# A hybrid encoder trunk with expert layers: the start addresses of the planned on-chip buffers

### What does this kernel compute?

```python
for l in range(DEPTH):                       # DEPTH = 2
    hn = rms_norm(h, norm_mix[l])
    z = hn @ w_in[l] + b_in[l]               # q, k, v, forget gates, conv, pool, 3 branch gates
    # forgetting attention (8 heads x 64), causal depthwise conv (31 taps), causal pooling
    m = g0 * y_att + g1 * y_conv + g2 * y_pool
    h = h + m @ w_out[l]
    hn = rms_norm(h, norm_ffn[l])
    if l % 2 == 0:
        h = h + (silu(hn @ w_ff_gate) * (hn @ w_ff_up)) @ w_ff_down
    else:                                     # top 2 of 8 experts, inner width 3584
        for e in range(8):
            h = h + combine[:, e:e+1] * ((silu(hn @ w_e_gate[e]) * (hn @ w_e_up[e])) @ w_e_down[e])
return h[:, N_META:]
```

### Which lines change?

Start and size of every planned buffer are rounded up to 512 bytes instead of 32.

```diff
-        base = -(-nc.sbuf_base // 32) * 32
+        LINE = 512
+        base = -(-nc.sbuf_base // LINE) * LINE
         top = {}
 
         def at(plan, name, shape, dt=F32, over=None):
 
             start = top.get(plan, base) if over is None else where[over]
             where[name] = start
-            top[plan] = max(top.get(plan, base), -(-(start + 4 * int(np.prod(shape[1:]))) // 32) * 32)
+            top[plan] = max(top.get(plan, base), -(-(start + 4 * int(np.prod(shape[1:]))) // LINE) * LINE)
             return nc.alloc_sbuf_tensor_at(name, shape, dt, offset=start)
```

### Where does the old version spend its time?

How to read it: one execution, slowest core, us unless ns; L and a number is a source line. 1 busy time by engine, 2 the same in 40 slices (tenths; PEclk the granted TensorE clock), 3 DMA queues, 4 the chain that set the end, 5 groups by cost and what they waited for, 6 DMA issues and landing times.

```text
span 1820.3 us, 26241 instructions
## 1 busy us (share of the span) xinstructions
PE 1756.1 (96%) x9882; PEld 1531.7 (84%) x9882; DVE 1372.5 (75%) x1330; ACT 1150.0 (63%) x1057; POOL 337.9 (19%) x130
## 2 busy tenths in 40 slices
PE   7989989999898998999999999999999999999997
PEld 6988979999898888888888888888888888888885
DVE  7963653450597365988888888888888888888887
ACT  4565443443445543777777777777777777777775
POOL 0335227778012520010000100101001001010010
PEclk9999989999999998999999999999999999999998
DMA  6532435554454236999999999999999999999994
GB/s 224 177 116 93 140 117 161 163 183 165 146 171 139 94 138 246 356 385 357 383 388 372 376 363 394 376 357 388 381 374 379 361 396 369 369 385 382 374 388 173
DMA packets 144254, 514.13 MB, mean 282 GB/s; under 512 B 8208, under 2 KB 81984, under 8 KB 95424
## 3 DMA queue, kind: packets, MB, share of 16 engines
q1 hardware_dynamic: 140208, 498.80, 73.0%
q0 software_dynamic: 3984, 14.45, 2.8%
HBM read 505.34 MB, written 7.88 MB: 282 GB/s over the span
## 4 chain that ended last, share of the span: by engine, by line
PE 91%; DVE 5%; ACT 2%; issue 1%; DMA 0%; POOL 0%; ACTq 0%; POOLq 0%; DVEq 0%
PE bank L1018 57%; PE bank L771 24%; PE bank L972 3%; PE bank L1063 2%; DVE bank L1489 1%; ACT w_hi L1117 1%; PE bank L881 1%; DVE w_lo L1362 1%; PE bank L786 1%; PE bank L904 1%; PE bank L905 1%; PE bank L814 0%; DVE gates L1584 0%; PE bank L1073 0%; DMA out_y<-ytok,slot_now 0%
## 5 line engine op out<-in xcount | busy, mean ns | idle before, releaser
L1702 DVE TENSOR_TENSOR w_lo<-raw,w_hi 128x2048 fp32r<-128x2048 f32 x381 | 867.3, 2290 | 117.7 <-ACT w_hi L1308 117.4
L1308 ACT ACTIVATE w_hi<-raw 128x2048 fp32r<-128x2048 f32 x378 | 727.8, 1925 | 212.6 <-PE bank L1018 212.6
L1018 PE MATMUL bank<-w_hi,xg_hi 128*128 128x512 f32 x1008 | 400.1, 397 | 1.2 <-DVE xg_lo L1709 1.2
L1018 PE MATMUL bank<-w_hi,xg_lo 128*128 128x512 f32 x1008 | 394.5, 391 | 0.0
L771 PE MATMUL bank<-hn_hi,w_hi 128*128 128x272 f32 (+1 forms) x1152 | 348.7, 303 | 22.8 <-DVE hn_lo L1386 8.6
L771 PE MATMUL bank<-hn_lo,w_hi 128*128 128x272 f32 (+1 forms) x1152 | 339.1, 294 | 0.0
L771 PE MATMUL bank<-hn_hi,w_lo 128*128 128x272 f32 (+1 forms) x1152 | 338.6, 294 | 0.0
L699 POOL TENSOR_TENSOR w_lo<-raw,w_hi 128x2048 fp32r<-128x2048 f32 (+1 forms) x53 | 240.2, 4552 | 240.4 <-ACT w_hi L1117 240.4
L1018 PE MATMUL bank<-w_lo,xg_hi 128*128 128x512 f32 x1008 | 272.0, 392 | 0.0
L771 PEld LDWEIGHTS bank<-hn_hi,w_hi 128*128 128x128 f32 x1152 | 225.5, 196 | 31.0 <-issue 19.3
L771 PEld LDWEIGHTS bank<-hn_lo,w_hi 128*128 128x128 f32 x1152 | 226.2, 196 | 0.5
(11 more groups left out here) (269 smaller groups left out, 1749.9 us busy)
## 6 DMA issues: line engine op xcount, KB each, us to landing
raw<-in_w_e SPq DMA_DIRECT2D x381, 1024.0 KB, 7.1
raw<-in_w_in SPq DMA_DIRECT2D x42, 1024.0 KB, 5.0
raw<-in_w_ff_gate SPq DMA_DIRECT2D x11, 1024.0 KB, 5.3
raw<-in_w_ff_up SPq DMA_DIRECT2D x11, 1024.0 KB, 5.3
raw<-in_w_ff_down SPq DMA_DIRECT2D x10, 1024.0 KB, 4.9
raw<-in_w_out SPq DMA_DIRECT2D x8, 1024.0 KB, 4.8
raw<-in_w_attn_o SPq DMA_DIRECT2D x4, 1024.0 KB, 5.0
fbm<-f_rows POOLq DMA_DIRECT2D x2, 1088.0 KB, 6.6
```

What stands on the lines that cost most here:

```text
L1018: mm = nc.tensor.matmul(bank[:, :], lhs, w[:, k, c:c + BANK], start=(first and n == 0), stop=(last and n == total - 1))
L1308: a_(w_hi[:, b % SPLIT, :], raw[:, b % RAW, :], ACT.Copy).then_inc(hi_ready, 1)
L1702: v.tensor_tensor(w_lo[:, b % SPLIT, :], raw[:, b % RAW, :], w_hi[:, b % SPLIT, :].bitcast(F32), ALU.subtract).then_inc(lo_ready, 1)
```

### What were the times without the change?

| | before |
|---|---|
| median of 3 runs | 1822.37 us (1821.16 to 1823.04) |
| the profiled execution, own time | 1822.11 us |
| its span | 1820.3 us |
| PE busy | 1756.1 us (96%) |
| DVE busy | 1372.5 us (75%) |
| ACT busy | 1150.0 us (63%) |
| POOL busy | 337.9 us (19%) |
| DMA | 514.13 MB, mean 282 GB/s |
| chain that ended last | PE 91%, DVE 5%, ACT 2% |

### What happened to the run time?

Change in run time: +0.77%.

The kernel after takes 1837.55 us (median of 4 runs, 1837.13 to 1837.99), beside 1822.7 us (1821.16 to 1824.77, 4 runs) before: a ratio of 1.0077 with a 95% interval of 1.0062 to 1.0092. It is slower by 15 us (0.8%), where no difference was forecast.

What follows compares the result with a forecast made beforehand. The prediction took the tensor engine's matmul stream to bound the kernel where the moved buffers are used most, the expert stage. Its terms summed as 0 - 0 + 0, leaving 1822.3 us, range 1819.5 to 1825.0.

Steps and rivals of the forecast that it cites:

- the matmul stream bounds the expert stage: Expert stage: tensor engine busy 1033.4 of 1040 us, so only shortening the matmuls or making them wait moves the end.
- the change adds no instruction and no byte: Whole kernel: the change only moves buffer starts, `raw` and those behind it by less than 512 bytes, and adds gaps.
- the mixers and the dense layer stay as they are: 100 to 400 us: PE busiest, 286.50 of 300 us; most tiles' 1088-byte rows lie off 512-byte lines whatever the start.
- The failed step: Expert matmuls: `w_hi` and `w_lo`, which feed most matmuls as moving operand, stay where they are; no effect counted.
- That term: The sum's entry for the expert-stage matmuls, put at 0.
- faster or slower transfers into `raw` come to nothing: Expert stage: transfers already wait 844.2 us for slots, so a faster landing only waits longer; gain 0.
- The way to a slower end that was named: Expert-stage subtraction on VectorE slows from 2.29 to 2.75 us, passing its slack by 0.11 us: cost 42 us, 1864 us.
- The chance of 0.10 for a slower end: Whole kernel: chance 0.10 of ending slower, beside 0.80 the same and 0.10 faster.

### Why was the prediction wrong?

The main cause: in the expert stage the pace of the matmuls depends on the distance, taken modulo 512 bytes, between the tile that the tensor engine streams and the tile that it loads as weights. The change moved the loaded tiles (`xg_hi`, `xg_lo`, `act_hi`, `act_lo`) by 192 bytes and left the streamed ones (`w_hi`, `w_lo`) where they were, so the distance went from 192 to 384 bytes. The mean step, from the start of one 512-column matmul to the start of the next, went from 229.0 to 232.4 ns; from the first to the last matmul of `w_hi` with `xg_hi` that is 14.6 us of the 15 us. With those four tiles moved and `raw` left in place the kernel took 1839.62 us; with `raw` and the other large buffers moved and those four put back, 1822.25 us. (Three small tables of the routing behind the four tiles went with them in both.)

- That the matmul stream bounds the expert stage: right. PE was busy for 1033.44 of 1040 us before and after, and 3.43 ns more a step, 15.1 us over 4390 steps, came out whole in the end: the span grew by 15.3 us.
- That the change adds no instruction and no byte, and that the mixers and the dense layer stay as they are: right. The first expert matmul starts at 727.9 us before and 728.0 us after.
- **The failed step: that the matmuls are left alone because `w_hi` and `w_lo` "are allocated apart and stay where they are".** They do stay. But a matmul has two operands in this memory, and the change moved the other one against them. The prediction had said that only what shortens the matmuls or makes them wait moves the end, and then its sum put nothing for the matmuls, without a reason beyond that sentence. That term measured +14.6 us.
- That faster or slower transfers into `raw` come to nothing: right. The transfers wait 858.4 us for slots instead of 844.2, and with `raw` on 512-byte lines and the four loaded tiles put back the time was 1822.25 us.
- The way to a slower end that was named, a subtraction slowed by `raw`, `w_hi` and `w_lo` beginning alike: wrong on two counts. It took 2290 ns before and after, and the three do not begin alike, since after the change `raw` begins on a 512-byte line and `w_hi` and `w_lo` 128 bytes behind one. The addresses were never worked out; with them in hand the 192 bytes between the operands would have been visible.
- The range (1819.5 to 1825.0 us) is hardly wider than the spread of the runs before the change (1821.16 to 1824.77 us), as if layout could cost nothing. The chance of 0.10 for a slower end stood on the subtraction alone.

That the lines of 512 bytes themselves do nothing was shown from both sides. With 192 unused bytes in front of `w_hi`, so that every buffer moved together and the loaded tiles came onto 512-byte lines, the kernel took 1821.81 us. With the four loaded tiles 128 bytes behind such a line, like the streamed ones, so at distance 0, it took 1815.02 us, the least of all. That it lies between the tensor engine's own two reads was shown by streaming an extra tile that no other engine touches in the loop: 1837.48 us with the loaded tiles at distance 384 from it, 1821.87 us at 192, with all other buffers unmoved. Which of the two reads waits for the other, and by what mechanism, is open, and no run took them apart. After the change the longest steps, of 240 and 241 ns, go with a weight load of 192 instead of 188 ns. But long loads do not measure the loss: 693 of them took 191 ns or more there, and only 412 in the slower kernel with `raw` left in place.

The Trainium skill, in SBUF — State Buffer, section "Who interferes with whom", gives the tensor engine two read ports, one for the moving operand and one for the weight load, and calls them independent. These runs do not agree: a difference in the place of the two operands alone was worth 15.6 us. On the engines against one another the same section of the Trainium skill says "PE and ACT never wait on anyone." Nothing here speaks against that: moving the ring that the transfers write and ScalarE and VectorE read left the time at 1822.25 us.

The Trainium skill, in TensorE: Matmul & The Clock Gate, section "Wait — 56ns, not 53.3ns?", has back-to-back matmuls, once the clock is at 2.4 GHz, at N / 2.4 GHz plus about 2.5 ns, 215.7 ns for 512 columns. Here, at a granted clock of 1.00 and with a load before every matmul, the step was 227.2 ns at distance 0, 229.0 at 192 and 232.4 at 384.

### What carries over to other kernels?

Before calling a change of layout neutral, write out the addresses of both operands of the matmuls that bound the kernel, and compare their distance, not only which tiles moved. Where PE shows no idle time and the end still moves, count its instructions in a fixed window: 4536, 4475 or 4568 matmuls in the same 1000 us was the finding, and the busy time told nothing. In this kernel the alignment was worth nothing for its own sake. In a stage that is bound by matmuls with a weight load each, the place of the loaded tile against the streamed one is a setting to be tried, and here it spans 1815.0 to 1839.6 us.

### What did the runs show of the hardware?

- The mean step of a 512-column matmul with a 128x128 weight load before each, at a granted clock of 1.00, by the distance from streamed to loaded tile modulo 512 bytes: 227.2 ns at 0, 229.0 at 192, 232.4 to 232.8 at 384. All distances tried are multiples of 64. The distances 0 and 384 are both multiples of 128 and differ, so it does not go by the distance modulo 128; whether by 256 or by 512 is open, and other distances were not tried.
- The addresses by themselves do not set the pace. Loaded tiles on a 512-byte line went at 229.0 ns when the streamed ones had moved with them and at 232.4 ns when they had not.
- The steps repeat in a pattern: three steps at distance 192; at 384 mostly seven, and for a part of the time two.
- Nothing hangs on the address of the ring alone: transfers into `raw` at 320 or 0 modulo 512 left the time at 1822 us.
